# Streaming encoder layer on eight cores: the norm sums, roots and VectorE order among the last three tiles' gates are rearranged

**Profile.** How to read it: one execution, slowest core, us unless ns; L and a number is a source line. 1 busy time by engine, 2 the same in 40 slices (tenths; PEclk the granted TensorE clock), 3 DMA queues, 4 the chain that set the end, 5 groups by cost and what they waited for, 6 DMA issues and landing times.

```text
span 745.9 us, 13379 instructions; the slowest of 8 cores (743.1 to 745.9 us)
## 1 busy us (share of the span) xinstructions
PE 703.0 (94%) x4424; PEld 438.9 (59%) x4424; DVE 494.1 (66%) x879; ACT 261.3 (35%) x473; POOL 197.3 (26%) x240
## 2 busy tenths in 40 slices
PE   5799999989899999999899999999999999999783
PEld 2355555545456666666566666666666666666452
DVE  3776687877744448657874698847854869456765
ACT  3536625431135552000543463000544540003573
POOL 4537342742004330001023300001022000011673
PEclk9999999999999999999999999999999999999997
DMA  8995100015608866679963299679973695846015
GB/s 170 215 178 187 65 2 1 2 22 97 114 0 129 146 115 114 113 122 154 169 123 58 36 194 200 118 137 144 171 138 58 114 189 100 144 74 100 1 49 180
DMA packets 23475, 82.77 MB, mean 111 GB/s; under 512 B 2192, under 2 KB 13968, under 8 KB 17008
## 3 DMA queue, kind: packets, MB, share of 16 engines
q0 software_dynamic: 12128, 66.34, 52.0%
q1 hardware_dynamic: 11280, 15.57, 6.5%
HBM read 137.95 MB, written 8.59 MB: 196 GB/s over the span
## 4 chain that ended last, share of the span: by engine, by line
PE 84%; DVE 5%; DMA 4%; ACT 3%; issue 3%; POOL 1%; DVEq 0%; ACTq 0%; SPq 0%; POOLq 0%
PE ps L388 28%; PE ps L428 27%; PE ps L344 13%; PE ps L369 7%; PE ps L446 5%; DMA arena<-w_in 3%; PE ps L378 2%; PE ps L436 1%; DVE arena L564 1%; ACT arena L1174 1%; DMA arena<-xt 1%; DVE arena L759 1%; DVE arena L694 1%; DVE arena L769 1%; PE ps L355 0%
## 5 line engine op out<-in xcount | busy, mean ns | idle before, releaser
L388 PE MATMUL ps<-arena 128*128 128x344 bf16 (+1 forms) x1536 | 233.9, 311 | 2.4 <-DVE arena L687 2.4
L388 PEld LDWEIGHTS ps<-arena 128*128 128x128 bf16 x1536 | 150.8, 98 | 81.7 <-issue 5.3
L428 PE MATMUL ps<-arena 128*128 128x344 bf16 (+1 forms) x1344 | 198.5, 310 | 0.2
L1234 ACT ACTIVATE arena<-arena 128x344 bf16<-128x344 f32 (+1 forms) x192 | 91.2, 489 | 264.7 <-DVE arena L694 264.2
L428 PEld LDWEIGHTS ps<-arena 128*128 128x128 bf16 x1344 | 131.2, 98 | 66.9 <-issue 1.3
L694 DVE TENSOR_SCALAR arena<-ps 128x344 f32<-128x344 f32 (+1 forms) x192 | 97.3, 515 | 68.7 <-ACT arena L1234 38.3
L344 PE MATMUL ps<-arena 128*128 128x416 bf16 (+1 forms) x640 | 123.7, 344 | 7.0 <-DMA arena<-w_in 5.1
L344 PEld LDWEIGHTS ps<-arena 128*128 128x128 bf16 x640 | 62.8, 99 | 61.4 <-issue 13.0
L752 DVE TENSOR_TENSOR arena<-arena,ps 128x344 f32<-128x344 f32 (+1 forms) x84 | 43.0, 512 | 61.6 <-PE ps L428 61.4
L1174 ACT ACTIVATE arena<-arena 128x1376 f32<-128x1376 f32 (+2 forms) x42 | 57.5, 1396 | 74.5 <-DVE arena L752 64.7
L446 PE MATMUL ps<-arena 128*128 128x344 bf16 (+1 forms) x384 | 66.4, 313 | 2.9 <-DVE arena L759 2.5
(11 more groups left out here) (78 smaller groups left out, 510.3 us busy)
## 6 DMA issues: line engine op xcount, KB each, us to landing
arena<-w_up POOLq DMA_DIRECT2D x24, 1024.0 KB, 9.8
arena<-w_down POOLq DMA_DIRECT2D x24, 1024.0 KB, 10.0
arena<-w_gate POOLq DMA_DIRECT2D x12, 512.0 KB, 12.9
arena<-xt SPq DMA_DIRECT2D x6, 832.0 KB, 8.2
yt<-arena SPq DMA_DIRECT2D x12, 344.0 KB, 3.8
arena<-w_in POOLq DMA_DIRECT2D x8, 512.0 KB, 20.0
yt<-arena SPq DMA_DIRECT2D x8, 352.0 KB, 12.5
arena<-w_out POOLq DMA_DIRECT2D x2, 1024.0 KB, 39.1
```

What stands on the lines that cost most here:

```text
L388: mm = h.matmul(ps[:, 0:MS[m]], lhsT=w[:, k, c % 4 * 128:c % 4 * 128 + 128], rhs=hm(m)[:, k, :], start=(k == 0), stop=(k == 7))
L428: mm = h.matmul(ps[:, 0:n], lhsT=w[:, k, :], rhs=f[:, k, :], start=(first and k == 0), stop=(k == 15), skip_group_check=not first)
L1234: h.activation(out=FB_(p, c % 2, half)[:, c // 2, :], in_=TMP[u % 6][:, 0:n], func=AF.Square).then_inc(f_done, 1)
```

**Old kernel.**

- time before, median of 3 (lowest to highest): 750.96 us (748.29 to 792.23)
- the profiled execution's own time: 747.43 us
- its span on the slowest core (core 3): 745.9 us
- PE, DVE, ACT, POOL busy over the span: 94%, 66%, 35%, 26%
- chain that ended last: PE, DVE, DMA, ACT, issue: 84%, 5%, 4%, 3%, 3%
- PE busy, 660 to 680 us (inside the last down product): 20.00 of 20.00 us
- PE busy, 700 to 710 us / 710 to 720 us: 6.97 / 7.90 of 10 us
- PE busy, 720 to 730 us / 730 to 746 us: 10.00 of 10 / 3.73 of 16 us

**Computes.**

```python
def _rms(x, g):
    x32 = x.astype(jnp.float32)
    y = x32 * lax.rsqrt(jnp.mean(x32 * x32, axis=-1, keepdims=True) + EPS) * g.astype(jnp.float32)
    return y.astype(x.dtype)

# one layer, d_model 1024, d_ff 4096
h = _rms(x, g_mix)
x = x + concat(conv_mix(h @ w_in), pool_mix(h @ w_in)) @ w_out
f = relu(_rms(x, g_mlp) @ w_up)
x = x + (f * f) @ w_down
x = x + (p @ w_ple) * sigmoid(_rms(x, g_ple) @ w_ple_gate)
# at the end of the trunk
y = _rms(x, g_final)
```

**Patch.** In the last three tiles' gates:

- TensorE: the total of tile 5's gate norm comes one gate later (after gate (4, 3) instead of (4, 2)), and its bank is held for one gate longer; the total of tile 4's final norm comes two gates earlier (after (5, 4) instead of (5, 6)).
- VectorE: the 8 scalings for tile 5's gates begin one product later and are put 2, 3, 3 behind three products; three of the five adds of tile 4's final norm come over from GpSimd; the scalings of tile 3 take another order among the products.
- ScalarE: the root for tile 5's gates comes one sigmoid later; the root of tile 4's final norm comes after the sigmoid (5, 3) instead of behind all of them; a one-column Exp is put where that root was.
- GpSimd: its adds for tile 3's final norm all move in among the additions of tile 4; its two adds for tile 4's final norm come behind that tile's last addition.

```diff
@@ tensor
         for m in (3, 4, 5):
             for d in range(KD):
                 gate(m, d)
-                if (m, d) in ((3, 3), (4, 2)):
+                if (m, d) in ((3, 3), (4, 3)):
                     total(m + 1, 2)
                     kept.add(BANK["n", m + 1, 2])
-                if m >= 4 and d == (1 if m == 4 else 0):
+                if m >= 4 and d == 1:
                     kept.discard(BANK["n", m, 2])
                 if m == 5 and d == 7:
                     kept.discard(BANK["n", 3, 3])
-                if m >= 4 and d == 6:
+                if (m, d) in ((4, 6), (5, 4)):
                     total(m - 1, 3)
                     kept.add(BANK["n", m - 1, 3])
@@ vector
         for d in range(KD):
             g_prod(4, d)
-            if d >= 4:
-                gh(5, 2 * d - 8)
-                gh(5, 2 * d - 7)
-        for d in range(KD):
-            y(3, d)
+            if d >= 5:
+                for k in {5: (0, 1), 6: (2, 3, 4), 7: (5, 6, 7)}[d]:
+                    gh(5, k)
+        for d in range(KD - 1):
+            if d < 6:
+                y(3, d)
             g_prod(5, d)
+            if d == 2:
+                adder(v, h, 4, 3, 1, 0)
+                adder(v, h, 4, 3, 1, 1)
+                adder(v, h, 4, 3, 0, 2)
+        y(3, 6)
+        y(3, 7)
         n = MS[LM]
         for d in (6, 7):
+            if d == 7:
+                g_prod(5, 7)
@@ scalar
-                if (m, d) in ((3, 3), (4, 3)):
+                if (m, d) in ((3, 3), (4, 4)):
                     root(m + 1, 2)
@@ scalar, last tile
             sigmoid(LM, d)
             if d == 1:
                 squares(LM - 1, 3, 1)
+            if d == 3:
+                root(LM - 1, 3)
             if d == 4:
                 final_square(0)
@@ scalar, end
         final_square(4)
         final_square(5)
-        root(LM - 1, 3)
+        h.activation(out=RT[3][:, 0:1], in_=epsb[:, 0:1], func=AF.Exp)
         final_g(3)
         final_g(5)
@@ gpsimd
         for m in (3, 4, 5):
-            if m == 3:
-                for d in range(7):
-                    g_add(3, d)
-                norm_adds(3, 3, (0, 0))
-                g_add(3, 7)
-                norm_adds(3, 3, (0, 1))
-            else:
-                g_add(m, 0)
-                norm_adds(m - 1, 3, (1, 0))
-                g_add(m, 1)
-                norm_adds(m - 1, 3, (1, 1), (0, 2))
-                g_add(m, 2)
-                g_add(m, 3)
-            if m == 4:
-                g_add(m, 4)
-                norm_adds(m, 3, (0, 0))
-                g_add(m, 5)
-                norm_adds(m, 3, (0, 1))
-                g_add(m, 6)
-                g_add(m, 7)
+            for d in range(8 if m < LM else 4):
+                g_add(m, d)
+                if m == 4 and d < 2:
+                    norm_adds(3, 3, (0, d))
+                if m == 4 and d == 2:
+                    norm_adds(3, 3, (1, 0))
+                if m == 4 and d == 3:
+                    norm_adds(3, 3, (1, 1), (0, 2))
+                if m == 4 and d == 7:
+                    norm_adds(4, 3, (0, 0), (0, 1))
```

**Estimate beforehand.** In the last 50 us engines wait for one another, with the last sigmoids becoming the chain: 3 to 5 us later, about 1 to 2 given back, in sum 0 to 4 us slower. Forecast 751.5 us, range 746.5 to 756.

**Effect.** Slower: a run takes 0.77% more time than it did.

| | before | after |
|---|---|---|
| time, median of 6 runs | 751.18 us | 754.82 us |
| ratio of after to before, 95% interval | | 1.0077 [1.0062, 1.0092] |
| span of the profiled execution, slowest core | 745.9 us | 752.6 us |
| mean span of the 8 cores | 744.9 us | 750.8 us |
| PE busy over the span | 703.0 us | 705.3 us |

The account below looks back on a forecast made before the run.

Parts of the forecast that it names:

- The stall of tile 4's gates: TensorE's wait moves from tile 5's total to tile 3's, some 5 us; gate (5, 0) 1.4 us earlier to 0.6 later.
- The sigmoids behind the root: Last tile, ScalarE: root between sigmoids costs two loads, about 3.6 us; the last sigmoid ends 3 to 5 us later.
- the shorter tail gives back about 1 to 2: After the last sigmoid: with the root gone from ScalarE's last stretch, about 1 to 2 us of the delay return.
- The other two ways that it named: Tile 4's sum stalls TensorE into low clock, 757 us (slower 0.02); ScalarE keeps up, about 748 us.

Follow-up runs that it names:

- The first half of the change alone: Kernel before with only tile 5's gate norm one gate later and tile 3's final sum among tile 4's additions; 749.18 us, ratio 1.0002.
- the second half alone: Kernel before with only tile 4's final norm changed (total, adds, root, one-column Exp) and tile 3's scalings reordered; 751.81 us, ratio 1.0037.

**Why the prediction was wrong.**

The prediction was 751.5 us, half a microsecond above the 750.96 us then known for the kernel before, with "0 to 4 us slower" as its sum. Measured were 754.82 us and a loss of 5.7 to 5.8 us; that 754.82 lies between the stated 746.5 and 756 us owes more to the width of that range than to the sum. The main cause is in the last tile: tile 4's root, put between the sigmoids (5, 3) and (5, 4), made ScalarE the chain. With it put back alone the changed kernel fell from a ratio of 1.0077 to 1.0024, about 4.0 us, and the stretch from the first sigmoid's table load (the mark) to the last Ln fell from 56.2 to 53.4 us in five cores (50.5 before the change). The second cause is a PSUM bank: the sum for the last tile's norm was dealt the bank that tile 3's final scalings read, and the last two of those stand behind VectorE's product (5, 6). With them moved ahead of product (5, 4) the kernel took 753.09 us, a ratio of 1.0049, and the stretch 1.8 us less in seven of eight cores. The two causes overlap: with the root put back, the wait before that sum fell from 1.57 to 0.93 us.

- **The stall of tile 4's gates: right in its mechanism, a little short in size.** Said was that the 3.03 us before tile 5's total go, that GpSimd's list up to tile 3's sum takes 9.7 us, and that TensorE waits some 5 us there with the low clock behind it. Measured: 0.35 us left, 9.56 us of GpSimd (703.04 to 712.60 us), 4.40 us of waiting, then a clock of 0.50 over 4.3 us, where it had been 0.57 over 4.0. The effect was to lie between 1.4 us less and 0.6 us more at gate (5, 0); that gate ended 0.9 us later (34.2 us after the mark before, 35.2 us after). The first half of the change alone took 749.18 us against 749.03, a ratio of 1.0002, with 1.0 us more in the trace.
- **The sigmoids behind the root: right in size, with two waits left out.** Said was that the last one ends 3 to 5 us later. It ended 45.56 us after the mark before (729.55 less 683.99) and 50.22 us after it in the changed kernel (735.25 less 685.03): 4.7 us later, of which 0.9 us are the stall above. But the root's detour was put at two loads and about 3.6 us; ScalarE first stood 3.04 us for tile 4's total, and TensorE then stood 2.10 us before gate (5, 7) for want of a bank, so that the last sigmoid came behind that gate. That the range still held is partly luck.
- **The step that failed: "the shorter tail gives back about 1 to 2".** From the end of the last sigmoid to the last Ln the kernel before took 4.99 us (729.55 to 734.54), the changed one 6.03 us (735.25 to 741.28). The term has the wrong sign, by 2 to 3 us. The prediction took ScalarE's list for the bound there, because it was the bound before. That list did get shorter, but with the root gone the Ln waited 2.82 us for TensorE: the last sum had started only at 736.27 us, and its 16 passes took 4.86 us without a break. Before, it had started at 728.83 us and done most passes while the squares came.
- **What the term could have been.** The trace before already bounds it: the last sum ended at 733.73 us, 0.81 us before the Ln, so a lighter ScalarE alone could give back no more than that. With the scalings moved earlier, so that the bank was free, the same stretch took 4.23 us in seven cores: 0.8 us given back. The other 1.8 us are the bank.
- **What hid it.** The prediction did not speak of tile 3's scalings, and so did not ask who waits for them: they are also what frees a bank. The change moved one of the last two behind product (5, 6), where the other already stood, and the root made that product late. Neither half of the change alone has that wait; a shift in the order of the totals changed which bank the last sum gets.
- **The other two ways that it named.** Tile 4's sum was to stall TensorE into the low clock (757 us): it did stall it, for 1.25 us, but the gate behind took 1.33 us, at the full clock. With ScalarE keeping up it was to be about 748 us: with the root put back it was 750.96 us, as TensorE still stood before tile 4's total (1.24 us) and before the last sum (0.93 us).
- **The sum.** Even by the prediction's own terms, 3 to 5 less 1 to 2 is 1 to 4 us; the forecast of half a microsecond lies below that. With the measured terms it is 4.7 + 1.0 = 5.7 us, the whole difference of the stretch (56.2 less 50.5).
- **What splits how.** The first half of the change alone costs 1.0 us in the traces, the second half alone 3.0 us (751.81 us, a ratio of 1.0037), and the bank, which only both together bring, 1.8 us: 5.8, against 5.7 for the whole. In the times the first half shows 0.1 us, with an interval of about 0.7 us on either side, so its 1.0 us is seen in the traces only.

Behind its wait, ScalarE's detour is two switches of table: from the first load (728.15 us) to the sigmoid (731.85 us) 3.70 us, of which 2.56 us are loads of 1.28 us. The Trainium skill (ScalarE: Activation LUTs, "What ACT_TABLE_LOAD costs") gives about 1283 ns for a load, and the trace agrees with 1.28 us. It also gives a drain of about 1380 ns with each switch; in this trace the second load starts 0.02 us after the Exp ahead of it has ended (730.08 + 0.46 to 730.56) and the sigmoid 0.01 us after that load (730.56 + 1.28 to 731.85), so no such drain shows here, and the measured 3.70 us decide.

**What to carry to other kernels.**

Taking an operation off the end of a list moves the bound to the next thing that was being waited for: follow the tail on every engine, not only on the one that gets lighter. Where buffers or banks are dealt in turn, moving one user changes who gets which; ask for each moved reader what its end sets free, and who is dealt that bank. A function that needs another table, put between calls of one that is in the critical order, costs two loads and whatever its own input makes it wait: here 2.56 and 3.04 us.

**What the runs showed of the hardware that was not expected.**

- After the same idle time of 2.1 us before gate (5, 7) the clock differed from core to core. In core 0 of the changed kernel with tile 3's last scalings earlier the gate's eight matmuls took 1.33 us, at a granted clock of 1.00; in core 1 of the same execution 2.39 us, at 0.53 (near the lower of the two levels, 1.2 GHz), and the last sum 5.46 instead of 4.79 us. That core ended last. The clock fell so in one core of eight there, in two of eight with the second half of the change alone, and in none of the changed kernel. Timeline of core 1:

```profile
731.96 2.39 PE L446 MATMUL ps<-arena 128*128 128x344 bf16 x8
...
734.14 5.46 PE L552 MATMUL ps<-arena 128*128 128x344 f32 x16
```

- An add on GpSimd of 344 elements took 0.91 us by itself and 1.41 us beside VectorE's adds with both inputs in SBUF. VectorE's pair of adds (688 and 344 elements) took 1.53 us all but alone (a GpSimd add ended 0.18 us into it), 2.01 us beside that short add, and 3.31 us beside GpSimd's long add (688 elements) and the short one behind it. The Trainium skill (GPSIMD Engine Reference, "Key points") says that GpSimd shares its SBUF interfaces with VectorE and that the two contend when a VectorE instruction has two SBUF inputs; these rows agree. This is why moving GpSimd's long add away let tile 5's sum be ready earlier: the pair ended 1.3 us sooner after the same start (698.71 us before, 698.73 us after when laid over it).

Rows of the kernel before (core 3), first all but alone, then beside the long add:

```profile
696.84 1.53 DVE L564 TENSOR_TENSOR arena<-arena 128x688 f32<-128x688 f32 x2
...
698.71 3.31 DVE L564 TENSOR_TENSOR arena<-arena 128x688 f32<-128x688 f32 x2
```

Row of the changed kernel (core 7), beside the short add at 700.00 us:

```profile
699.77 2.01 DVE L564 TENSOR_TENSOR arena<-arena 128x688 f32<-128x688 f32 x2
```
